# Reordering the preparation steps of a time-mixing head pair in a hybrid encoder layer

### Which function is being tuned?

```python
# rwkv7_group
w_log = -jax.nn.softplus(-(w0 + jnp.tanh(w_l) @ w2)) - 0.5
decay = jnp.exp(-jnp.exp(w_log))
a = jax.nn.sigmoid(a0 + a_l @ a2)
kk = heads(k * k_k)
kk = kk / jnp.maximum(jnp.sqrt(jnp.sum(kk * kk, axis=-1, keepdims=True)), 1e-12)
k = k * (1.0 + (a - 1.0) * k_a)
y = wkv7(rh, heads(decay), kh, vh, -kk, kk * ah)
y = group_norm(y) * ln_w + ln_b
y = y + jnp.sum(rh * kh * r_k, axis=-1, keepdims=True) * vh
# wkv7, per token
sa = jnp.einsum('bhvk,bhk->bhv', state, at)
state = state * wt + sa * bt + vt * kt
y = jnp.einsum('bhvk,bhk->bhv', state, rt)
# around it
h = h + concat([mla_group(...), rwkv7_group(...)]) @ w_out
h = h + mem_cross_attention(rms_norm(h, ca_norm), mem_n, ca_wq, ca_wkv, ca_wo)
h = h + squared_relu_mlp(rms_norm(h, mlp_norm), w_up, w_down)
```

### Which lines change?

It moves steps between slots and changes no operation. In `prep`, VectorE's `k2`, `nkk`, `kt`, `at`, `b`, `bt`, `rk` stand one in each of the slots 11 to 17 (before: 14, 14, 15, 15, 16, 20, 21). The bonus term (`rk0`, `rk1` on TensorE, `bv0`, `bv1` on VectorE) comes ahead of the masked products `al` (slots 18, 19, then 20 to 23; before: `al` in 22 to 25, then 26, 27). The substitution runs in slots 28 to 35 with two steps in each (before: 30 to 36, three in the last). GpSimd's `kh` and `bh` stand in slots 13 and 16 (before: both in 22). The load of the next pair's low-rank weights is issued behind the load of the solved blocks instead of ahead of the wait for the substitution. In the last pair three memory and head copies change slots.

```diff
--- before.py
+++ after.py
@@ -462,12 +462,12 @@
         def each(names):
             return [f"{x}_{n}" for n in range(PAIRS) for x in names]
 
-        P_PE = Steps(sem("prep_pe"), each(["lw0", "lw1", "la0", "la1", "ks0", "ks1", "al0", "al1", "al2", "al3",
-                                           "rk0", "rk1"]))
+        P_PE = Steps(sem("prep_pe"), each(["lw0", "lw1", "la0", "la1", "ks0", "ks1", "rk0", "rk1",
+                                           "al0", "al1", "al2", "al3"]))
         P_ACT = Steps(sem("prep_act"), each(["tw0", "tw1", "ta0", "ta1", "kksq", "kl0", "kl1", "kf", "W", "Wi", "wt0", "wt1", "afirst"]))
         P_DVE = Steps(sem("prep_dve"), each(
             ["kk", "t1p", "L", "na", "am", "k2", "nkk", "kt", "at", "b", "bt", "rk",
-             "al0", "al1", "al2", "al3", "x0", "x1", "bv0", "bv1"]
+             "bv0", "bv1", "al0", "al1", "al2", "al3", "x0", "x1"]
             + [x for j in range(BLK - 1) for x in (f"xm{j}", f"xa{j}")] + ["xt"]))
         P_POOL = Steps(sem("prep_pool"), each(["rt", "kh", "bh"]))
         O_PE = Steps(sem("post_pe"), each(["vs0", "vs1", "lg0", "lg1"]))
@@ -519,7 +519,7 @@
             i = 9 * (h - BESIDE) + q
             if i < 8:
                 return (2 * i + 1, 2 * i + 2) if h >= BESIDE else ()
-            return ((17, 20), (21,), (22, 23), (24, 25), (26, 27), (), (30, 31), (32, 33), (34, 35), (36,))[i - 8]
+            return ((17,), (), (18, 19), (20, 21), (22, 23, 24), (), (28, 29), (30, 31), (32, 33), (34, 35, 36))[i - 8]
 
         mm_act, mm_dve, mm_pe = sem("mem_act"), sem("mem_dve"), sem("mem_pe")
 
@@ -621,8 +621,6 @@
 
             def inverse(n):
 
-                if n + 1 < PAIRS:
-                    lora_first(n + 1)
                 sp.wait_ge(P_DVE.sem, P_DVE.at(f"xt_{n}", -1))
                 sp.dma_start(blocks_in_dram(1), bX).then_inc(x_blocks_stored, 16)
                 sp.dma_start(blocks_in_dram(2), bXT).then_inc(x_blocks_stored, 16)
@@ -646,6 +644,8 @@
             for p in range(PAIRS):
                 if p < PAIRS - 1:
                     sp.dma_start(o_places[p], o_dram[p]).then_inc(o_loaded, 16)
+                if p < PAIRS - 1:
+                    lora_first(p + 1)
                 if p < PAIRS - 1:
                     blocks(p + 1)
                     inverse(p + 1)
@@ -784,12 +784,13 @@
                     nc.gpsimd.tensor_tensor(rAR[i][:, :, 1, :], proj[:, T_R + n, :].rearrange("p (w t) -> p w t", w=NW),
                                             rW.rearrange("p (w t) -> p w t", w=NW),
                                             ALU.mult).then_inc(P_POOL.sem, P_POOL.one(f"rt_{n}"))
-                if s == 22:
-                    pool.wait_ge(P_DVE.sem, P_DVE.at(f"rk_{n}", -1))
+                if s == 13:
+                    pool.wait_ge(P_DVE.sem, P_DVE.at(f"kt_{n}", -1))
                     nc.gpsimd.tensor_tensor(rKh[i].rearrange("p (c t) -> p c t", c=NC),
                                             proj[:, T_K + n, :].rearrange("p (c t) -> p c t", c=NC), wt,
                                             ALU.mult).then_inc(P_POOL.sem, P_POOL.one(f"kh_{n}"))
-                if s == 22:
+                if s == 16:
+                    pool.wait_ge(P_DVE.sem, P_DVE.at(f"bt_{n}", -1))
                     nc.gpsimd.tensor_tensor(rBh[i].rearrange("p (c t) -> p c t", c=NC),
                                             rB[i].rearrange("p (c t) -> p c t", c=NC), wt,
                                             ALU.mult).then_inc(P_POOL.sem, P_POOL.one(f"bh_{n}"))
@@ -1128,7 +1129,7 @@
                         pe.wait_ge(acc_free, U_OUT + 2)
                         pe.wait_ge(rp_act, 2)
                     else:
-                        r_at(P_DVE, f"bv1_{n - 1}")
+                        r_at(P_DVE, f"al3_{n - 1}")
                     low_rank(lora_wa[wa, 0:P], wa, T_CQWA, 7, 0).then_inc(sem_, one("lw0"))
                 if s == 3:
                     r_at(P_ACT, f"tw0_{n}")
@@ -1145,11 +1146,17 @@
                 if s == 7:
                     r_at(P_ACT, f"kl0_{n}")
                     block_sums(1, C_BO, rBh[i], 7).then_inc(sem_, one("ks1"))
-                if 22 <= s < 26:
-                    k = s - 22
+                if s == 18:
+                    r_at(P_ACT, f"kl1_{n}")
+                    r_at(P_DVE, f"rk_{n}")
+                    block_sums(0, C_BO, proj[:, T_R + n, :], 7).then_inc(sem_, one("rk0"))
+                if s == 19:
+                    r_at(P_DVE, f"bv0_{n}")
+                    block_sums(1, C_BO, proj[:, T_R + n, :], 7).then_inc(sem_, one("rk1"))
+                if 20 <= s < 24:
+                    k = s - 20
                     if k == 0:
-                        r_at(P_ACT, f"kl1_{n}")
-                        r_at(P_DVE, f"rk_{n}")
+                        r_at(P_DVE, f"bv1_{n}")
                         r_at(P_ACT, f"afirst_{n}")
                     else:
                         r_at(P_DVE, f"al{k - 1}_{n}")
@@ -1160,12 +1167,6 @@
                             last = nc.tensor.matmul(PS[chunk(c), 7, CH * j:CH * j + CH], rAR[i][rows, w, 0, chunk(c)],
                                                     rB[i][rows, win(w)][:, chunk(c)], start=True, stop=True)
                     last.then_inc(sem_, one(f"al{k}"))
-                if s == 26:
-                    r_at(P_DVE, f"al3_{n}")
-                    block_sums(0, C_BO, proj[:, T_R + n, :], 7).then_inc(sem_, one("rk0"))
-                if s == 27:
-                    r_at(P_DVE, f"bv0_{n}")
-                    block_sums(1, C_BO, proj[:, T_R + n, :], 7).then_inc(sem_, one("rk1"))
 
             def post(m, s):
 
@@ -1365,7 +1366,7 @@
 
             def memory_sums():
 
-                r_at(P_DVE, f"bv1_{PAIRS - 1}")
+                r_at(P_DVE, f"al3_{PAIRS - 1}")
                 for kt in range(KT):
                     pe.wait_ge(mm_act, kt // 4 + 1)
                     last = nc.tensor.matmul(PS[:, 7, 0:MEM], con[:, C_ONE:C_ONE + 1].broadcast_to([P, P]),
@@ -1756,7 +1757,7 @@
                     wt = rW.rearrange("p (c t) -> p c t", c=NC)[:, :, CH - 1]
                     nc.scalar.copy(rWT[i][:, :, 0], wt[0:HD]).then_inc(sem_, one("wt0"))
                     nc.scalar.copy(rWT[i][:, :, 1], wt[HD:P]).then_inc(sem_, one("wt1"))
-                if s == 17:
+                if s == 14:
                     r_at(P_DVE, f"nkk_{n}")
                     if n >= 2:
                         r_at(L_PE, f"tok{n - 2}_{NW - 1}")
@@ -1812,7 +1813,7 @@
                     r_at(M_DVE, f"ot{PAIRS - 1}_1")
                 if kt >= 4:
                     r_at(O_DVE, f"out1_{kt - 4}")
-                if kt in (4, 6):
+                if kt in (4, 5):
                     act.wait_ge(mn_rest, 2 if kt == 4 else 4)
                 nc.scalar.copy(xn[:, at, 0, :], mixed(kt)).then_inc(head_ready, 1)
 
@@ -1844,7 +1845,7 @@
                     memory_high(1)
                 if s == 23:
                     memory_high(2)
-                if s == 39:
+                if s == 34:
                     memory_high(3)
                 if s in (35, 36):
                     mixed_high(s - 31)
@@ -2311,17 +2312,17 @@
                 if s == 10:
                     own("na")
                     r(nc.vector.tensor_scalar(rT1, rA, 1.0, vec[:, V_KA + n:V_KA + n + 1], ALU.add, ALU.mult), "am")
-                if s == 14:
+                if s == 11:
                     own("am")
                     r(nc.vector.scalar_tensor_tensor(rT1, rT1, 1.0, kk_, ALU.subtract, ALU.mult, reverse0=True), "k2")
-                if s == 14:
+                if s == 12:
                     r_at(P_ACT, f"kf_{n}")
                     r(nc.vector.scalar_tensor_tensor(rKK, rB[i], 1e12, rKK, ALU.min, ALU.mult), "nkk")
-                if s == 15:
+                if s == 13:
                     own("k2")
                     r_at(P_ACT, f"Wi_{n}")
                     r(nc.vector.tensor_tensor(kk_, rT1, rWi, ALU.mult), "kt")
-                if s == 15:
+                if s == 14:
                     own("nkk")
                     if n >= 2:
                         r_at(L_PE, f"tok{n - 2}_{NW - 1}")
@@ -2329,16 +2330,22 @@
                         rAR[i][:, :, 0, :].rearrange("p w (c t) -> p w c t", c=2)[:, :, :, 1:CH],
                         rKK.rearrange("p (w c t) -> p w c t", w=NW, c=2)[:, :, :, 1:CH],
                         rW.rearrange("p (w c t) -> p w c t", w=NW, c=2)[:, :, :, 0:CH - 1], ALU.mult), "at")
+                if s == 15:
+                    r(nc.vector.tensor_tensor(rA, rA, rKK, ALU.mult), "b")
                 if s == 16:
-                    r(nc.vector.tensor_tensor(rA, rA, rKK, ALU.mult), "b")
-                if s == 20:
                     own("b")
                     r(nc.vector.tensor_tensor(rB[i], rA, rWi, ALU.mult), "bt")
-                if s == 21:
+                if s == 17:
                     r_at(P_POOL, f"rt_{n}")
```

(27 more changed lines are left out.)

### Where does the old version spend its time?

How to read it: one execution, slowest core, us unless ns; L and a number is a source line. 1 busy time by engine, 2 the same in 40 slices (tenths; PEclk the granted TensorE clock), 3 DMA queues, 4 the chain that set the end, 5 groups by cost and what they waited for, 6 DMA issues and landing times.

```text
span 1870.9 us, 29587 instructions
## 1 busy us (share of the span) xinstructions
PE 1753.1 (94%) x11732; PEld 1360.5 (73%) x11732; DVE 1002.5 (54%) x1589; ACT 781.7 (42%) x1498; POOL 703.6 (38%) x505
## 2 busy tenths in 40 slices
PE   4999999998998888899999999989999999999996
PEld 3777767665666666667898767868888888888885
DVE  6542333234464656354350172278866785884787
ACT  4212222234232443352121231267666766766763
POOL 2220202011120202141242202288786876868761
PEclk9999999998689998999999999999999999999998
DMA  5110000000202111333211101112112121120202
GB/s 198 47 28 27 23 31 12 20 5 18 51 8 53 19 43 19 108 105 113 99 34 45 45 1 34 34 72 87 35 57 85 29 68 44 47 90 23 68 1 90
DMA packets 81679, 94.32 MB, mean 50 GB/s; under 512 B 53648, under 2 KB 56208, under 8 KB 81552
## 3 DMA queue, kind: packets, MB, share of 16 engines
q1 hardware_dynamic: 81552, 92.56, 16.0%
HBM read 82.57 MB, written 9.98 MB: 49 GB/s over the span
## 4 chain that ended last, share of the span: by engine, by line
PE 85%; DVE 8%; issue 2%; ACT 2%; POOL 1%; DMA 1%; SPq 0%; DVEq 0%; ACTq 0%; POOLq 0%
PE PS L1583 32%; PE PS L914 16%; PE PS L962 7%; PE PS L1088 3%; PE PS L1059 3%; PE PS L1073 2%; PE PS L1113 2%; PE PS L1530 1%; PE PS L1509 1%; PE PS L1406 1%; PE PS L1116 1%; PE PS L1308 1%; PE PS L1391 1%; PE PS L1250 1%; PE PS L1296 1%
## 5 line engine op out<-in xcount | busy, mean ns | idle before, releaser
L1583 PE MATMUL PS<-memr,wsp 128*128 128x512 f32 x1332 | 320.8, 392 | 0.9 <-POOL wsp L875 0.9
L914 PE MATMUL PS<-xn,wsp 128*128 128x512 f32 x1344 | 310.0, 392 | 6.2 <-DVE xn L2114 6.2
L914 PEld LDWEIGHTS PS<-xn,wsp 128*128 128x128 f32 x1344 | 253.8, 189 | 61.6 <-DVE xn L2114 4.6
L1583 PEld LDWEIGHTS PS<-memr,wsp 128*128 128x128 f32 x1332 | 250.3, 188 | 56.0 <-POOL wsp L875 1.3
L753 POOL CAST wsp<-wraw 128x1024 fp32r<-128x1024 f32 x40 | 43.4, 1085 | 480.3 <-PE PS L914 306.3
L1583 PE MATMUL PS<-memr,wraw_r 128*128 128x512 f32 x684 | 167.8, 394 | 5.0 <-DVE memr L2686 3.3
L1583 PEld LDWEIGHTS PS<-memr,wraw_r 128*128 128x128 f32 x684 | 129.1, 189 | 35.0 <-DVE memr L2686 3.7
L962 PE MATMUL PS<-xn,wsp 128*128 128x512 f32 x576 | 146.3, 400 | 4.5 <-DVE proj L2164 4.4
L875 POOL TENSOR_TENSOR wsp<-sa,wsp 128x512 fp32r<-128x512 f32 x86 | 115.0, 1339 | 81.0 <-ACT wsp L2003 80.9
L1695 ACT ACTIVATE H<-PS,mst 128x128 f32<-128x128 f32 (+3 forms) x64 | 47.4, 741 | 204.4 <-DVE mst L2245 202.8
L962 PEld LDWEIGHTS PS<-xn,wsp 128*128 128x128 f32 x576 | 104.6, 188 | 36.3 <-issue 16.3
(11 more groups left out here) (334 smaller groups left out, 3164.9 us busy)
## 6 DMA issues: line engine op xcount, KB each, us to landing
wraw<-in_weights_dram SPq DMA_DIRECT2D x40, 512.0 KB, 3.6
sa<-in_weights_dram SPq DMA_DIRECT2D x32, 512.0 KB, 4.3
H<-in_x_dram SPq DMA_DIRECT2D x16, 512.0 KB, 6.3
sbx<-in_weights_dram SPq DMA_DIRECT2D x32, 256.0 KB, 2.7
sa<-in_weights_dram SPq DMA_DIRECT2D x32, 256.0 KB, 2.6
H<-in_weights_dram SPq DMA_DIRECT2D x8, 512.0 KB, 7.6
out_dram<-sbx SPq DMA_DIRECT2D x16, 256.0 KB, 2.1
a_dram<-H SPq DMA_DIRECT2D x16, 128.0 KB, 2.5
```

Source lines behind the costliest of these rows:

```text
L914: last = nc.tensor.matmul(PS[:, 2 * k + half, :], wsp[:, k, kt, a, :], src[:, at, b, HALF * half:HALF * half + HALF], start=(i == 0 and (a ...
L1583: last = nc.tensor.matmul(PS[:, g % PS_BANKS, :], w[:, a, win(k)], x[:, b, :], start=(k == 0 and (a, b) == (0, 0)), stop=(k == ROWS - 1 an ...
```

### How long did it take before?

| | us |
|---|---|
| median of 3 runs | 1872.72 (1869.08 to 1877.47) |
| the profiled execution | 1872.72 |
| its span | 1870.9 |
| TensorE busy | 1753.1 (94%) |
| VectorE busy | 1002.5 (54%) |
| ScalarE busy | 781.7 (42%) |
| GpSimd busy | 703.6 (38%) |

### What was expected?

The bound was TensorE's in-order queue, with VectorE and ScalarE answering in short turns, over four serial pairs. Terms of -3 -1.6 -1.5 +1 +1.5 summed to about -4 us, giving 1869 us, range 1862 to 1876.

### Faster or slower?

New time over old: 1.0105, so slower.

| | us |
|---|---|
| before, median of 4 | 1870.90 (1860.04 to 1877.47) |
| the changed kernel, median of 4 | 1888.32 (1884.84 to 1896.58) |
| ratio | 1.0105, 95% interval 1.0062 to 1.0149 |
| the profiled execution of the changed kernel | 1877.80, span 1876.0 |

The change makes the kernel slower by about 1%. The profiled execution is the fastest of eight executions of the changed kernel; its mean granted clock is 0.972, the other seven have 0.957 to 0.965. So its trace shows where the waits are, but less of the loss than the times do. The ratios in this document are those on record with their intervals; they differ by up to 0.13% from the quotient of the two medians beside them.

What follows compares the result with a forecast made beforehand.

Steps and rivals of the forecast that it cites:

- The low-rank weights: Pair starts: requested later, landing time near 3 us, needed near 597.8; perhaps 0.5 us lost in each of three pairs.
- The last pair: In the last pair of time-mixing heads, two long VectorE operations leave the tight turns: about 1.5 us gained.
- the tight turns: Short turns in which VectorE and ScalarE answer TensorE's in-order queue; two long VectorE operations leave them in the last pair.
- The bunch ahead of the transition matrices: Five long VectorE operations before the transition-matrix addition get spread: 9 of 11.1 us exposed, 1.5 to 2 lost per pair, 3 kept.
- The first half: Spreading the five VectorE operations exposes roughly 9 us of the 11.1 us of waits for the transition matrices.
- The solved blocks: The earlier inverse lets the solved blocks land sooner; TensorE's one wait for them, 1.6 us, counted as gained.
- The last attention head: Masked products come a slot later there, so loaded blocks may arrive 1 us after VectorE wants them: 1 us lost.
- The way to the other side: Slower ending: late low-rank weights and operations between doubling evictions each cost 2 us more per pair, near 1878 us; chance 0.06.
- the operations between the doubling evictions: Three of the five long VectorE operations now stand there; in the slower case they cost 2 us more per pair.
- something that might recover sooner: The granted clock, low at the end of attention; recovering sooner would end clearly faster, over 0.5% faster given 0.15.

### Why was the prediction wrong?

The forecast was 1869 us (1862 to 1876), no change, with 0.06 for slower. Measured were 1888.32 us against 1870.90, ratio 1.0105 (1.0062 to 1.0149). The main cause is the one DMA that was put later: the load of the next pair's low-rank weights, issued behind a 512 KB load. Moved alone in the kernel before, it makes it slower by 0.83% (1883.96 us against 1868.35, interval 0.54 to 1.11%). With this load alone put back, the changed kernel took 1871.17 us, ratio 1.0030. The second cause is a memory copy placed three slots ahead of the step it waits for, about 0.4% with the new order of the preparation.

- **The low-rank weights, forecast at 0.5 us in each of three pairs.** This is the step that failed. That the load would be late was right. But its landing time was taken as near 3 us, which it has in its old place (3.1); behind the 512 KB load the weights were used 3.4 to 5.1 us after issue. And the need was taken as 3.8 us behind the issue, from a start of pair 1 in the kernel before in which TensorE ran in part at half clock (a group of doubling products took 1.43 us, in the changed kernel 0.92); in the changed kernel TensorE wanted the weights 2.1, 2.4 and 4.0 us after issue. The waits came to 4.7 us (2.6, 1.0 and 1.1) instead of 1.5. The larger part was not in the sum at all: the clock that such a wait costs. In the changed kernel the wait of 2.58 us in pair 0 was followed by 20 us at half clock, and the pair took 92.6 us; with the load alone put back it took 81.4 (the kernel before took 89.9, its clock at half there without a wait for the load). With the load moved alone, a wait of 1.86 us in pair 1 was followed by 17 us at a mean clock of 0.58, where the kernel before had 1.00, and the pair took 89.7 us instead of 83.4. Over its repeated executions the mean granted clock was 0.961 against 0.969. The loss of about 15 us in that run, with 3.4 us of such waits in its trace, is thus mostly clock. The Trainium skill, TensorE: Matmul & The Clock Gate, section HAM oscillation, describes such a case: short bursts of matmuls with a wait for a DMA of about 3 to 5 us between them let the array's clock fall back to half. The trace agrees in kind, but the single waits ahead of the fall were shorter here, 1.5 to 2.6 us, among others of under 1 us.
- **The last pair, forecast as a gain of 1.5 us.** This step failed in its sign. The forecast counted the two VectorE operations that left the tight turns, and didn't follow the semaphore of the ScalarE copy that moved with them. The high copy of the fourth memory tile went from slot 39 to 34, and it waits for VectorE's bias step in slot 37. ScalarE stood 4.34 us, the solve copy stood behind it, TensorE waited 4.63 us, and its clock over the next 15 us was 0.68 (0.89 in the kernel before); the stretch took 109.1 us instead of 102.4. With these copies put back it took 100.2. In the old order of the preparation the times did not show this cost (1.0089 with the copies moved, 1.0083 without), though the stretch took 110.0 us instead of 103.7 in the traces. The Trainium skill, TensorE: Matmul & The Clock Gate, section on the architecture of the array, calls ScalarE's and VectorE's queues strict FIFO; the trace agrees, as the solve copy ran only behind the copy that waited.
- **The bunch ahead of the transition matrices, forecast as 3 us kept of 9.** The first half held: the wait fell from 11.1 to 3.5 us. But the waits at the three kinds of doubling turns grew from 2.0, 2.0 and 1.0 us to 9.6, 4.3 and 2.5, together 11.4 us, where 4.5 to 6 were forecast. The mechanism was right, the size was off: `kt`, at 1.22 us with GpSimd idle, took 2.83 us in three pairs beside GpSimd's product. Nor was the clock in this term: TensorE slowed behind the new waits of 2.7 us (solve products of up to 1.97 us instead of 1.12), as it had behind the old ones of 3.1. The new order alone measured 0.9992 (0.9965 to 1.0019), so the forecast of a gain of 3 us can be neither shown nor refuted.
- **The solved blocks, forecast as 1.6 us gained.** This gain is not shown. The wait for them in pair 1 went, but one came in pair 0, which had none: 0.5 us in the changed kernel, and 2.3 to 4.2 us in the four other runs with the new order.
- **The last attention head, forecast as 1 us lost.** VectorE waited 0.5 us for the loaded blocks there. TensorE's wait for the output eviction of attention, which was not in the forecast, grew from 2.3 to 4.2 us, since `nkk` stood ahead of it at 3.38 us, beside a GpSimd product. The size came out near by luck.
- **The way to the other side.** The slower outcome was given as the late weights and the operations between the doubling evictions, each 2 us more per pair, near 1878 us; by these terms it is 12 us above 1869, or 1881. The first is the main cause; the second cost nothing in time. The clock was thought of only as something that might recover sooner. A wait that is new in a stretch of small matmuls can also bring it down, and that was the larger number.

### What carries over to other kernels?

Before a small load is moved behind others, don't take its landing time from its old place, where nothing stands ahead of it, and take the time until its data is used from a stretch at full clock. A new standstill of 1.5 to 2.6 us in a stretch of small matmuls should be priced with the half-clock stretch that can follow it: where the clock fell here, the pair lost three to seven times the length of the wait. When a step is moved to an earlier slot, look up the slot of everything it waits for on the other engines: if that is later than the new slot, the whole queue behind the step moves back instead.

### What was not expected of the hardware?

- Every wait of 1.5 to 2.6 us that TensorE had for the low-rank weights was followed by half clock (products of 1.12 us took 2.07), while waits of 1.0 and 1.1 us in the changed kernel's pairs 1 and 2 were not (products stayed at 1.12). A wait of 1.06 us, in the kernel before with the load and the copies moved, was followed by it too, so these runs give no sharp bound.
- The order of two DMA issues on one queue, 0.7 us apart, decided whether TensorE waited for a 128 KB load: behind the 512 KB load it landed 3.2 to 4.7 us after issue and was waited for in two of three pairs, ahead of it 2.6 to 4.0 us after issue and was not, and the ratio went from 1.0062 to 1.0016. The Trainium skill, DMA: Bandwidth & Descriptors, section Queues, rings and completion order, says that each DMA engine consumes its descriptors in ring order; the two runs agree with that.
- The granted clock differs from execution to execution of the same kernel, and the time with it: over 17 executions of the kernel before, 1859.2 us at a mean clock of 0.973 and 1881.3 us at 0.963. One trace is therefore a poor measure of a change of this size.
